# Gate projection of the retention heads in three float32r passes, with the first stage and the exponential table reordered

## The edit

The two units of `rg` weights are split into high and low parts, and `project_split` replaces `project_own` for them: 24 passes of 128 x 512 instead of 8 float32 products. ScalarE gets four `weight_hi` behind the first exponentials, VectorE four `weight_lo` around `block_lo(5, ...)`, and VectorE's rows `gate_row(2)`, `mod2_row(3)`, `gate_row(3)` and others change places. In the first stage `mod1_unit(k + 2)` comes behind the first block's step of tile k (before: ahead of it, from k = 1), and `mod1_columns` behind the second block's step. The first head of each pair of tiles (own block alone) is modulated and split ahead of the other two blocks, not that of tile 0 alone. A one-element exponential ahead of each round of `exps` loads its table before the wait for the maxima. The table of high-part buffers follows.

```diff
--- before.py
+++ after.py
@@ -64,7 +64,7 @@
 STREAM = [("mod1", _k) for _k in range(KT)] + WEIGHTS[:1] + MIXED + LATER
 FIRST_OUT, FIRST_UP = 14, 22
 N_HALVES = 2 * len(WEIGHTS)
-WHOLE = set(WEIGHTS[3:9]) | {("up", 0)}
+WHOLE = set(WEIGHTS[3:5] + WEIGHTS[7:9]) | {("up", 0)}
 H2_PARTS = [(0, 4), (4, 8)]
 SPLIT = [_n for _n in range(N_HALVES) if WEIGHTS[_n // 2] not in WHOLE]
 RAW_EARLY = 5
@@ -78,12 +78,12 @@
     return SPLIT.index(n)
 
 
-def ring_slots(users, spans):
+def ring_slots(users, spans, given=()):
 
     slots, before, held = [], [], [None] * len(spans)
     for n in range(users):
         free = [i for i, (first, last) in enumerate(spans) if first <= n < last]
-        slot = min(free, key=lambda i: -1 if held[i] is None else held[i])
+        slot = given[n] if n < len(given) else min(free, key=lambda i: -1 if held[i] is None else held[i])
         slots.append(slot)
         before.append(held[slot])
         held[slot] = n
@@ -91,7 +91,10 @@
 
 
 RAW_SLOT, RAW_BEFORE = ring_slots(len(STREAM), [(0, len(STREAM))] * RAW_EARLY + [(STREAM.index(_u), len(STREAM)) for _u in LATE_FROM])
-HI_SLOT, HI_BEFORE = ring_slots(len(SPLIT), [(0, len(SPLIT))] * 2 + [(2, 6)] * 2 + [(6, len(SPLIT))] * (HI_LO + 2))
+OWN_HALVES = 10
+EARLY_HI = 5
+HI_SLOT, HI_BEFORE = ring_slots(len(SPLIT), [(0, len(SPLIT))] * 2 + [(0, OWN_HALVES)] * 2 + [(0, len(SPLIT))] +
+                                [(OWN_HALVES, len(SPLIT))] * (HI_LO + 1), (0, 1, 2, 3, 0, 1, 4, 0, 3, 4))
 UNIT = {u: n for n, u in enumerate(STREAM)}
 
 
@@ -240,7 +243,7 @@
         OWN = room(4)
         own_f = at("own_f", [KT, P], OWN)
         RAWS += [WKV + 8 * KB * i for i in range(RAW_WKV)] + [HT + 16 * KB, KDEC]
-        HIS = [MIXA, PRT, PR, PR + 4 * KB] + [WKV + 32 * KB + 4 * KB * i for i in range(HI_LO)] + [HT + 12 * KB, OWN]
+        HIS = [MIXA, PRT, PR, PR + 4 * KB, OWN] + [WKV + 32 * KB + 4 * KB * i for i in range(HI_LO)] + [HT + 12 * KB]
         HID = WKV + 52 * KB
         hid = at("hid", [2, HALF], HID)
         hidt_hi = at("hidt_hi", [2, 4, P], HID + 4 * KB, F32R)
@@ -499,8 +502,8 @@
 
                 banks = [ps[:, b, :] for b in block_banks(0)]
                 pe.wait_ge(s_kvhi, k + 1)
-                if k == 0:
-                    pe.wait_ge(s_head, 2)
+                if k % GROUP == 0:
+                    pe.wait_ge(s_head, k + 2)
                 else:
                     pe.wait_ge(s_fhi, k + 1)
                 for j in range(2):
@@ -508,8 +511,8 @@
                 pe.wait_ge(s_kvlo, k + 1)
                 for j in range(2):
                     pe.matmul(banks[j], ht_hi[:, k, 0, :], wkv_lo[:, k, cols(j, HALF)], start=False, stop=False)
-                if k == 0:
-                    pe.wait_ge(s_headlo, 1)
+                if k % GROUP == 0:
+                    pe.wait_ge(s_headlo, k // GROUP + 1)
                 else:
                     pe.wait_ge(s_flo, k + 1)
                 for j in range(2):
@@ -565,9 +568,11 @@
                     mm.then_inc(s_used, 1)
 
 
-            def project_split(first, bank):
+            def project_split(first, bank, before=None):
 
                 for n in range(first, first + 4):
+                    if before is not None:
+                        before(n - first)
                     wait_half(n)
                     for j in range(2):
                         k = 2 * (n - first) + j
@@ -624,17 +629,15 @@
             keep_warm(6)
             pe.wait_ge(s_rms, 1)
             for k in range(KT):
-                if k >= 1 and k + 2 < KT:
-                    mod1_unit(k + 2)
                 for s in range(FIRST):
                     if s == 1:
                         pe.wait_ge(s_flo, k + 1)
                     mm = block_step(s, k) if s else first_step(k)
-                    if s == 0 and k == 0:
-                        mod1_unit(2)
+                    if s == 0 and k + 2 < KT:
+                        mod1_unit(k + 2)
                     if k == KT - 1:
                         mm.then_inc(s_block, 1)
-                    if s == 0 and k % GROUP == 1 and k + 1 < KT:
+                    if s == 1 and k % GROUP == 1 and k + 1 < KT:
                         mod1_columns((k + 1) // GROUP)
 
             for n in range(2):
@@ -740,7 +743,7 @@
             project_block(4, hooks(4))
 
             pe.wait_ge(s_v, 4)
-            project_own(10, BANK_RG, lambda n: attend(0) if n == 2 else None)
+            project_split(10, BANK_RG, lambda n: attend(0) if n == 2 else None)
             for s in range(5, BLOCKS):
                 project_block(s, hooks(s))
 
@@ -955,10 +958,12 @@
                 slot, before = HI_SLOT[c], HI_BEFORE[c]
                 if before is not None:
                     act.wait_ge(s_used, SPLIT[before] + 1)
-                elif slot >= 4 + HI_LO:
+                elif slot >= EARLY_HI + HI_LO:
                     act.wait_ge(s_block, BLOCKS)
-                elif slot >= 4:
-                    act.wait_ge(s_free, (slot - 4) // 2 + 1)
+                elif slot >= EARLY_HI:
+                    act.wait_ge(s_free, (slot - EARLY_HI) // 2 + 1)
+                elif slot == EARLY_HI - 1:
+                    act.wait_ge(s_used, 10)
                 act.activation(hi_half(n), raw_half(n), ACT.Copy).then_inc(s_whi, 1)
 
             def kv_hi(k):
@@ -970,9 +975,9 @@
                 act.wait_ge(s_fsv, k + 1)
                 act.wait_ge(s_mod1, k // GROUP + 1)
                 first = 0
-                if k == 0:
+                if k % GROUP == 0:
                     act.activation(ht_f[:, k, 0, :], ht_f[:, k, 0, :], ACT.Identity, bias=shift1[:, k:k + 1], scale=a1[:, k:k + 1]).then_inc(s_head, 1)
-                    act.wait_ge(s_head, 1)
+                    act.wait_ge(s_head, k + 1)
                     act.activation(ht_hi[:, k, 0, :], ht_f[:, k, 0, :], ACT.Copy).then_inc(s_head, 1)
                     first = 1
                 f, hi = (t[:, k, first:, :].rearrange("p a b -> p (a b)") for t in (ht_f, ht_hi))
@@ -1097,6 +1102,7 @@
             act.activation(rq[:, :, :].rearrange("p a b -> p (a b)"), ps[:, BANK_RQ, :], ACT.Copy).then_inc(s_rqc, 1)
 
             def exps(r):
+                act.activation(sd2[:, :], eps[:, :], ACT.Exp)
                 act.wait_ge(s_nm, r + 1)
                 for i in range(4):
                     act.activation(pr[:, r, i // 2, i % 2, :], pr[:, r, i // 2, i % 2, :], ACT.Exp, bias=nm[:, r, i:i + 1],
@@ -1115,8 +1121,14 @@
 
 
             exps(0)
-            modulate(5)
+            weight_hi(10)
+            weight_hi(11)
+            act.wait_ge(s_qkt, 1)
+            weight_hi(12)
+            modulate(5, [0])
             copy_probs(0)
+            weight_hi(13)
+            modulate(5, [1])
 
             values(4)
             root(6)
@@ -1159,7 +1171,7 @@
             for j in range(2):
                 gc = act.activation(gates[:, cols(j, HALF)], ps[:, GATE_BANKS[j], :], ACT.Copy)
             gc.then_inc(s_gatec, 1)
-            half = [10]
+            half = [OWN_HALVES + 4]
 
             def next_hi(count):
                 for _ in range(count):
@@ -1294,15 +1306,16 @@
                 dve.wait_ge(s_ft, k + 1)
                 link(dve.tensor_copy(own_f[:, k, :], ht_f[:, k, 0, :]))
 
-            def head_lo():
-
-                dve.wait_ge(s_head, 2)
-                dve.tensor_tensor(ht_lo[:, 0, 0, :], ht_f[:, 0, 0, :], ht_hi[:, 0, 0, :].bitcast(F32), ALU.subtract).then_inc(s_headlo, 1)
+            def head_lo(k):
+
+                dve.wait_ge(s_head, k + 2)
+                link(dve.tensor_copy(own_f[:, k, :], ht_f[:, k, 0, :]))
+                dve.tensor_tensor(ht_lo[:, k, 0, :], ht_f[:, k, 0, :], ht_hi[:, k, 0, :].bitcast(F32), ALU.subtract).then_inc(s_headlo, 1)
 
             def first_lo(k):
 
                 dve.wait_ge(s_fhi, k + 1)
-                first = 1 if k == 0 else 0
+                first = 1 if k % GROUP == 0 else 0
                 f, hi, lo = (t[:, k, first:, :].rearrange("p a b -> p (a b)") for t in (ht_f, ht_hi, ht_lo))
                 dve.tensor_tensor(lo, f, hi.bitcast(F32), ALU.subtract).then_inc(s_flo, 1)
 
@@ -1372,12 +1385,7 @@
             for g in range(GROUPS):
                 mod1_group(g)
                 kv_lo(GROUP * g)
-                if g == 0:
-                    dve.wait_ge(s_head, 2)
-                    link(dve.tensor_copy(own_f[:, 0, :], ht_f[:, 0, 0, :]))
-                    head_lo()
-                else:
-                    own_copy(GROUP * g)
+                head_lo(GROUP * g)
                 first_lo(GROUP * g)
                 for k in range(GROUP * (g + 1), min(GROUP * (g + 2), KT)):
                     first_scaled(k)
@@ -1459,28 +1467,31 @@
             biased(0)
             add_squares(6)
             normalise(0)
+            weight_lo(10)
+            weight_lo(11)
+            weight_lo(12)
             block_lo(5, 0)
+            keys(4)
+            weight_lo(13)
             block_lo(5, 1)
             gate_row(2)
```

(10 more changed lines are left out.)

## The program it belongs to

```python
def hybrid_layer(x, c_act, norm1_g, norm2_g, w_ada, b_ada, w_in, q_norm_g, k_norm_g, sinks, ret_norm_g, w_out, w_mlp1, w_mlp2):
    ada = (c_act @ w_ada + b_ada)[:, None, :]
    shift1, scale1, gate1, shift2, scale2, gate2 = jnp.split(ada, 6, axis=-1)
    h = rms_norm(x, norm1_g) * (1.0 + scale1) + shift1
    proj = h @ w_in
    aq, ak, av, rq, rk, rv, rg = jnp.split(proj, offsets, axis=-1)
    attn = sliding_window_sink_attention(aq, ak, av, q_norm_g, k_norm_g, sinks)   # softmax over 256 keys and a sink
    ret = multiscale_retention(rq, rk, rv, rg, ret_norm_g)                        # ends in silu(rg) * GroupNorm(o)
    mixed = jnp.concatenate([attn, ret], axis=-1) @ w_out
    x = x + gate1 * mixed
    h = rms_norm(x, norm2_g) * (1.0 + scale2) + shift2
    return x + gate2 * (jnp.square(jax.nn.relu(h @ w_mlp1)) @ w_mlp2)
```

## Where the time went without the edit

| what | value |
|---|---|
| time before, median of 3 runs | 290.37 us (289.91 to 291.01) |
| the profiled execution | 292.15 us, slowest core's span 290.6 us |
| spans of the 8 cores | 284.9 to 290.6 us |
| busy TensorE / VectorE / ScalarE | 266.5 / 209.6 / 165.8 us |
| DMA | 81.01 MB, mean 279 GB/s |
| chain that ended last | PE 71%, queue issue (SPq) 14%, DMA 5%, DVE 4% |
| `weight_lo` on VectorE, 128 x 1024 | 1221 ns each |
| `weight_hi` on ScalarE, 128 x 1024 | 1053 ns each |
| `mod2_row`, `gate_row` on VectorE | 2346 ns each |
| PE waits for DMA of `w_ada` | 3.7 us in 3 waits, the longest 1.9 |
| PE waits at the turn of the probabilities (L686) for VectorE | 0.6 us, once |

### Profiler output for the unedited kernel

One profiled execution on the slowest core, in us unless ns is written; L12 is line 12 of the kernel. 1 busy time (PEld: TensorE's weight loads), 2 busy tenths in 40 slices (PEclk: granted clock), 3 DMA queues, 4 the chain that ended last, 5 costly groups with the idle time before them and its releaser, 6 DMA issues.

```text
span 290.6 us, 4280 instructions; the slowest of 8 cores (284.9 to 290.6 us)
## 1 busy us (share of the span) xinstructions
PE 266.5 (92%) x1324; PEld 203.1 (70%) x1324; DVE 209.6 (72%) x270; ACT 165.8 (57%) x258; POOL 4.2 (1%) x9
## 2 busy tenths in 40 slices
PE   0089999799999999999999999979999999999994
PEld 0057676578988658558878864747788888888783
DVE  0544364238969796796697946885999999899783
ACT  3505343357693525945935015778987698678650
POOL 1020000020000000000000000000000000000000
PEclk9999999979999999999999999999999999999999
DMA  5999998899559999689368899999999999999901
GB/s 109 308 292 310 309 285 259 225 303 306 226 167 272 318 317 349 232 255 320 160 177 360 196 277 355 324 347 339 336 345 309 315 333 335 335 346 330 375 23 72
DMA packets 29485, 81.01 MB, mean 279 GB/s; under 512 B 1872, under 2 KB 11288, under 8 KB 28440
## 3 DMA queue, kind: packets, MB, share of 16 engines
q1 hardware_dynamic: 28832, 79.24, 84.2%
q0 software_dynamic: 240, 0.68, 1.0%
q10 hardware_dynamic: 392, 0.82, 0.9%
HBM read 80.22 MB, written 0.52 MB: 278 GB/s over the span
## 4 chain that ended last, share of the span: by engine, by line
PE 71%; SPq 14%; DMA 5%; DVE 4%; issue 3%; ACT 1%; DVEq 0%; ACTq 0%
PE ps L473 17%; PE ps L475 17%; PE ps L477 16%; SPq L407 7%; SPq L438 6%; DMA raw<-in_w_ada 5%; PE ps L564 4%; PE ps L766 2%; PE ps L551 2%; PE ps L896 1%; PE ps L876 1%; PE ps L694 1%; PE ps L686 1%; PE ps L507 1%; PE ps L650 1%
## 5 line engine op out<-in xcount | busy, mean ns | idle before, releaser
L1250 DVE TENSOR_TENSOR lo<-raw,hi 128x1024 fp32r<-128x1024 f32 x72 | 83.8, 1221 | 4.7 <-ACT hi L962 4.6
L962 ACT ACTIVATE hi<-raw 128x1024 fp32r<-128x1024 f32 x72 | 71.3, 1053 | 5.1 <-DMA raw<-in_w_mlp 4.6
L473 PE MATMUL ps<-wkv_hi,ht_hi 128*128 128x512 f32 x112 | 37.3, 414 | 0.0
L475 PE MATMUL ps<-wkv_lo,ht_hi 128*128 128x512 f32 x112 | 34.8, 392 | 0.0
L477 PE MATMUL ps<-wkv_hi,ht_lo 128*128 128x512 f32 x112 | 34.6, 390 | 0.0
L477 PEld LDWEIGHTS ps<-wkv_hi,ht_lo 128*128 128x128 f32 x112 | 21.0, 188 | 4.7
L475 PEld LDWEIGHTS ps<-wkv_lo,ht_hi 128*128 128x128 f32 x112 | 21.0, 188 | 4.7
L473 PEld LDWEIGHTS ps<-wkv_hi,ht_hi 128*128 128x128 f32 x112 | 19.9, 191 | 5.3 <-issue 2.4
L473 PE MATMUL ps<-hi,hidt_hi 128*128 128x512 f32 x64 | 20.8, 396 | 0.1
L475 PE MATMUL ps<-lo,hidt_hi 128*128 128x512 f32 x64 | 20.4, 390 | 0.0
L477 PE MATMUL ps<-hi,hidt_lo 128*128 128x512 f32 x64 | 20.4, 390 | 0.0
(11 more groups left out here) (201 smaller groups left out, 415.4 us busy)
## 6 DMA issues: line engine op xcount, KB each, us to landing
raw<-in_w_mlp SPq DMA_DIRECT2D x32, 1024.0 KB, 21.3
raw<-in_w_ada SPq DMA_DIRECT2D x32, 512.0 KB, 9.9
raw<-in_w_ada SPq DMA_DIRECT2D x8, 1024.0 KB, 10.4
raw<-in_w_in SPq DMA_DIRECT2D x7, 1024.0 KB, 12.1
wkv_f<-in_w_in SPq DMA_DIRECT2D x8, 512.0 KB, 13.7
stg<-x_later SPq DMA_DIRECT2D x5, 512.0 KB, 8.8
raw<-in_w_out SPq DMA_DIRECT2D x4, 512.0 KB, 8.3
raw<-in_w_out SPq DMA_DIRECT2D x2, 1024.0 KB, 12.6
```

Source lines behind the costliest of these rows:

```text
L473: pe.matmul(b, thi, w, start=first, stop=False)
L475: pe.matmul(b, thi, w, start=False, stop=False)
L962: act.activation(hi_half(n), raw_half(n), ACT.Copy).then_inc(s_whi, 1)
L1250: dve.tensor_tensor(lo_half(n), raw_half(n), hi_half(n).bitcast(F32), ALU.subtract).then_inc(s_wlo, 1)
```

## Timing with the edit

Run time went up by 1.7%.

The changed kernel took 295.6 us in the median (294.76 to 297.75) against 290.69 us (289.91 to 292.0) of the kernel before: ratio 1.0173, 95% interval 1.0142 to 1.0204, so it is slower by about 5 us. In the profiled executions the eight spans rose from 286.8 to 291.1 us in the mean, and from 290.6 to 294.7 us on the slowest core, again core 2.

The account below looks back on a forecast made before the run. The prediction took TensorE's path from 57 us on as the bound. First stage -1.5, exponentials -0.6 and gate projection net -0.7 sum to -2.8 us; with 0.3 taken back for the stream, 287.9 us, range 285.8 to 290.6.

Parts of the forecast that it names:

- From 57 us on TensorE has almost no gap, so what the change takes from its path should move the end.: Whole kernel from 57 us: TensorE's path sets the end, and three pieces on it sum to -2.8 us.
- First stage, -1.5 us: Last modulation weights at 57.4 us: the step moved ahead fills TensorE's 1.89 us idle; the later first-head chain gives back 0.5.
- Exponential table, -0.6: At the exponentials: the 1.28 us table load leaves the chain, where TensorE waits only 0.6 us; -0.6 us.
- gate projection, -1.5 with 0.8 given back at the second turn of the probabilities: Float32 products of 3.43 + 3.63 us become 24 passes, 5.5 us; VectorE's late maxima cost about 0.8; net -0.7 us.
- The stream, +0.3 us: MLP weight stream, at DMA share 1.00, moves earlier only where buffers come free earlier; 0.3 us taken back.
- The way to the other side, 292.5 us: VectorE's extra 4.9 us delay modulation and gate rows, the stream starts later, TensorE starves in the MLP; chance of slower 0.12.

## Looking back

### Why the prediction was wrong

The prediction was 287.9 us, faster by 2.5; the changed kernel took 295.6 against 290.7 us, slower by 1.7%.

The main cause: the change reorders the reads that free the buffers of the weight stream, the stream falls behind, and TensorE, which had not waited for output weights on any core, waits for them on all eight, 2.0 us in the mean and 3.4 at most. In the mean of the cores the load of block 7's tokens is issued 4.7 us later behind the start of the `rq` projection than before (26.3 and 21.6 us), VectorE reads the third gate row 4.7 us later (27.7 and 23.0) and the fourth 12.6 us later (42.9 and 30.3). At 45 us behind that start the stream has moved 37.4 MB instead of 38.7, at 70 us 43.8 instead of 44.2, and the first unit of output weights lands at 73.0 us instead of 69.7. The output projection behind the wait takes another 1.1 us in the mean, nearly all of it on the three cores whose clock fell, and the MLP 0.8. The second cause is the first stage, which costs about 1.9 us by itself.

- **"From 57 us on TensorE has almost no gap, so what the change takes from its path should move the end."** This step failed. A busy engine says nothing of how much later its next operand may come. Before the change the first unit of output weights landed 1.0 to 2.8 us ahead of TensorE's need, 1.6 in the mean. In the changed kernel TensorE comes 0.3 us earlier and the unit 3.3 us later, so the end moved by what the stream lost and not by what TensorE won. With the first stage alone changed, one core already waited 1.0 us. With all work of the split away, ScalarE's old order and the fourth gate row at its old place, TensorE came 0.7 us earlier than before the change, which that margin would have held; but the weights landed 1.8 us later (71.5 us), and TensorE waited 1.3 us in the mean.
- **First stage, -1.5 us.** Wrong in sign: put alone into the kernel before, it made it slower by 0.64% (0.41 to 0.87), 1.9 us. The 1.89 us of idle time that it was to fill were read on the slowest core alone; the other seven waited 0 to 1.5 us at once for modulation weights. In the changed kernel all such waits from 22 us on fell from 1.2 to 0.3 us in the mean of the cores. Against that, all cores now wait four times for the first head of a pair of tiles, 1.7 us in total instead of 0.3, as the columns come one step later and only one block's step hides ScalarE and VectorE. The prediction had given 0.5 for this, and it is 1.4. So the projection of `rq` begins 0.6 us later in the mean; how this becomes 1.9 us at the end is not shown. Where the old idle time was there, the gain came: on the slowest core the projection of `rq` began 1.1 us earlier.
- **Exponential table, -0.6, and gate projection, -1.5 with 0.8 given back at the second turn of the probabilities.** The mechanisms were right: -0.3 us, -1.4 us and +1.2 us in the mean of the cores. The first is half of what was forecast, as the wait of 0.6 us that it went by was again the slowest core's: four cores had 0.4 to 1.0 us of it, four had none. The load of 1.28 us left its place behind the maxima, and the exponentials began 0.1 us behind them. The Trainium skill, "ScalarE: Activation LUTs", "What ACT_TABLE_LOAD costs", gives 1283 ns for the load and some 1380 ns of drain; the trace agrees on the first (1.28 us) and shows the exponential 0.02 us behind the load, so the measured 1.3 us is what there was to win. All three together are -0.3 us until TensorE is ready for the output weights (71.31 and 71.03 us behind `rq`), and there the stream took it back.
- **The stream, +0.3 us.** The term that was mis-sized most: 2.0 us of waiting, 1.1 us more for the output projection, mostly at the low clock, and 0.8 us in the MLP, where four cores wait 0.6 to 2.1 us for the hidden layer's low part (two waited 0.3 to 0.4 before), are 3.9 of the 4.2 us by which the mean span grew. The prediction looked at where the stream runs full, in the MLP, and not at where it stands idle: between 118 and 130 us on the slowest core the DMA moved 1.1 MB instead of 2.6. Of the some 1.2 MB that the stream is behind at 45 us, 0.9 are made up in the next 5 us, in which the kernel before moved only 0.3 MB; but at 70 us, when TensorE is about to ask for the output weights, some 0.5 MB are missing, and the DMA is full there.
- **The way to the other side, 292.5 us.** It named late rows and a late stream, and that was the direction; it put the waiting into the MLP, and most of it came at the output weights. But the 4.9 us of VectorE's subtractions were not it: cutting them to 8 of 1024 columns, with the fourth gate row at its old place, left the ratio at 1.0202 (1.0136 to 1.0268) against 1.0234 (1.0197 to 1.0271). ScalarE's 4.2 us of high parts were some of it in that order: with them cut in the same way the ratio was 1.0114 (1.0055 to 1.0173), and with both engines' parts cut 1.0153 (1.0077 to 1.0229). More than 1% stays without that work, and with plain float32 products in the otherwise changed kernel 1.30% does, so most of the loss lies in places in the order of the engines. The fourth gate row moved behind the second softmax round costs 0.82% (0.43 to 1.21) in the kernel before, alone; there the first output weights landed 2.5 us later. The second half of `modulate(5)` stands behind the copy of the probabilities and behind a high part that on four cores waits for TensorE to have used a buffer; the load of block 7, all loads queued behind it, and VectorE's rows wait for `modulate(5)`. With it put back whole, and the split's work away, block 7 was loaded at 20.6 us again, but the wait for output weights did not fall.

The parts nearly add up: 0.64% for the first stage and 0.82% for the late row are 1.46%; the change without the split measured 1.30% (0.83 to 1.78), the whole 1.73% (1.42 to 2.04). What the split as a whole adds is therefore about 0.4%, and not settled. Nor do the rows add up in all places: with the split in the kernel, the fourth gate row at its old place gave 2.34%, not less: VectorE then reaches the second softmax round 2.3 us later and TensorE waits 3.1 us there, while the wait for the output weights is still 1.3 us in the mean. No run put the fourth gate row, ScalarE's order and the first stage back together with the split kept, so what the split would cost in the old order is open.

### What to carry to other kernels

Where engines run in program order and their reads free the buffers of one load stream, an instruction that is off the critical path still has a deadline: the stretch in which the DMA would otherwise stand idle. Before work is put ahead of such a read, look at the DMA share in the windows around it, and at how much earlier than needed the next weights land: a wait of zero does not tell that margin, which was 1.6 us in the mean here. And read a gain that rests on idle time on all cores, not on the slowest alone.

### What the runs showed of the hardware

The first two units of output weights are loaded in four transfers that each write 64 of 128 partitions. While they move, the DMA is fully busy at about half the rate of what follows. In the kernel before, on core 2, they are issued from 158.4 us and land 6.7 to 10.1 us later, and whole units follow (stretch, length, busy time of TensorE's products and weight loads, VectorE, ScalarE and GpSimd, granted clock, DMA share, GB/s):

```profile
163.00:166.00 3.00, 3.00 (x15) 2.45 (x14) 3.00 (x2) 0.00 (x0) 0.00 (x0) 1.00 1.04 223
166.00:169.00 3.00, 3.00 (x14) 2.47 (x14) 3.00 (x2) 0.00 (x0) 0.00 (x0) 1.00 1.04 227
169.00:172.00 3.00, 3.00 (x15) 1.99 (x14) 1.42 (x3) 0.60 (x1) 0.00 (x0) 1.00 1.02 218
172.00:175.00 3.00, 3.00 (x18) 2.04 (x17) 0.00 (x0) 0.60 (x1) 0.00 (x0) 1.00 1.00 396
```

At that rate the 2 MB of the four take about 9 us (an estimate), ahead of the very products that wait for them. In the MLP the DMA moves 330 GB/s at the same share. The Trainium skill, "DMA: Bandwidth & Descriptors", "Rules for kernel authors", says that two transfers to the two halves of the partitions serialize, and advises one transfer to 128; the rate here agrees with no gain from the second half. That the halves are the reason was not tried by itself.

The clock fell to the 1.2 GHz level in the profile of the change behind the three longest waits, of 3.1 to 3.4 us (0.63 and 0.50 granted behind 3.37 us on core 2), and the stretch from the output weights to the MLP took 26.7 us on the two cores that waited longest, 25.5 on the third, 23.8 on the core that waited 0.2. The length of the wait alone does not tell: with the fourth gate row put back into the changed kernel, a core that waited 2.1 us had 0.50 behind it, and with ScalarE's order put back too and the split's work away, a core that waited 3.0 us kept 1.00.
